# Recurrent mixer: doubling levels on the two diagonal 64x64 blocks of each head, the last level as block substitution on the values

## The chip, the cores and the metric

The kernel runs on one core of one Trainium2 chip. The metric is the device time of one execution in microseconds (us), as the median of several runs. The engines are named as in the profile: PE is TensorE (matrix products; PEld are its weight loads), DVE is VectorE, ACT is ScalarE, POOL is GpSimd, SP is SyncE, which issues DMAs.

## What is computed

One inference step of a trunk of two layers over 128 context tokens and 512 latent tokens (five tiles of 128 tokens), width 1024. Each layer has four parallel mixers, an output projection and a retrieval of experts. The change concerns mixer A, a bidirectional recurrence with 4 heads of 64 channels, once forwards (lane 0) and once backwards (lane 1):

```python
def wkv7_scan(r, w, k, v, kk, a, s0, reverse):
    def step(s, inp):
        r_t, w_t, k_t, v_t, kk_t, a_t = inp
        s_kk = jnp.einsum('bhvk,bhk->bhv', s, kk_t)
        s = (s * w_t[:, :, None, :] - s_kk[..., None] * (kk_t * a_t)[:, :, None, :]
             + v_t[..., :, None] * k_t[..., None, :])
        return s, jnp.einsum('bhvk,bhk->bhv', s, r_t)
    ...
```

The kernel takes 128 tokens at a time. Within a tile each token depends on those before it, which is a triangular system of 128 equations for each head: (I − C) u = b, with C strictly triangular, b the right side from state and values, and u the corrected values (64 columns for a head). Outputs and the next state are products with u.

## The kernel before, in words

The program is a row of stages, each closed by a barrier of all engines: a begin stage (modulation, norm, input projection), then in each layer the recurrent mixer (`stage_rwkv`), the rest of the mixers (`stage_mix`), attention and experts; layer 1 begins with a norm and projection of its own. Every engine has its own instruction stream, and waits are semaphores written out by hand.

`stage_rwkv` walks over `PAIRS`, the list of turns. A turn has a tile that is *solved* and the next tile (of the other lane) that is *prepared*; there are 10 tiles (five steps of two lanes), so the first turn only prepares, nine do both, and the last only solves. The order in which an engine takes the pieces of both is written out in a loop at the end of its block and is the same in each turn.

Preparing a tile has seven parts: low-rank logits (parts 1 and 2), cumulated decays (part 3), scaled keys and queries (part 4), their transposes (part 5), the products of keys and queries (`products`, part 6, line 695; 16 instructions of 64 rows, in banks by the parity of the head), masks (`mask`, line 880), and the start of the inverse (part 7: the transpose `c0` at line 702 and the identity added at lines 934 and 936).

Solving a tile inverts I − C by doubling. `inv` holds the inverse of the diagonal blocks of size 2^j and `invT` its transpose. Level j takes the part `ct` of C that joins two neighbouring blocks (made by POOL's mask at line 858), and does three products over all four heads, each a full 128x128 matrix: `cx` = C·inv (line 712, copied out of PSUM by ACT at line 826), `xcx` = inv·cx (line 721, added to `inv` by DVE at line 949) and `xy` (line 725, added to `invT` at line 952). Levels 1 to 6 join blocks of 2 to 128. Each product of four heads is eight PE instructions, two for a product in fp32. In level 4 the right side b is formed (lines 734 and 736). After level 6 come the products of outputs with state and values (lines 754, 756), the solution u = invT·b (line 744, copied by ACT at line 832), the next state from state and values (764, 765), the transpose `c0` of the prepared tile, and the products with u (771, 775), which DVE keeps at lines 957 and 959.

On PE the solved tile's `cx` of level j stands before part j of the prepared tile, and that before `xcx` and `xy`:

```python
for solved, prepared in PAIRS:
    for j in range(1, 7):
        if solved:
            level_cx(j, *solved)
        if prepared:
            prepare(j, *prepared)
        if solved:
            if j == 4:
                right_side(*solved)
            level_xy(j, *solved)
```

On DVE part j of the prepared tile stands before the adds of level j. The functions that the change touches:

## Time and profile before

| what | value |
|---|---|
| median of 3 runs | 4744.47 us (4742.32 to 4747.49) |
| profiled execution, span from first to last instruction | 4879.1 us (it has no other time of its own on record) |
| PE busy | 4306.5 us, 88% of the span |
| DVE busy | 3358.2 us, 69% |
| POOL busy | 2007.6 us, 41% |
| ACT busy | 911.5 us, 19% |
| mean granted TensorE clock | 0.938 of full speed |

Busy time is the union of an engine's instructions; matrix products are pipelined and their ends are modelled, so a busy PE is not PE at its peak. The profiled execution is longer than the median of the runs, so a saving read from it is to be scaled. Line numbers are those of the kernel before.

### The profile page before, as it was taken

The numbers are of one execution on the slowest core, as the hardware profiler recorded it, in microseconds if no ns is written. First come the engines' busy times: TensorE is split into PE (matmuls) and PEld (weight loads), VectorE is DVE, ScalarE is ACT, GpSimd is POOL, SyncE is SP. The second block draws the span as 40 slices with busy tenths as digits, with TensorE's granted clock in tenths as the row PEclk, the third lists the DMA queues.
The fourth block names the chain that finished last, engine by engine and source line by source line (L and its number), as shares of the span: only waits on it lengthen the run. The fifth ranks groups of instructions, "written<-read, shape, count | busy, mean of one in ns | idle before, by whom it ended". The sixth has DMA issues, their size and how long they took to land. (4 is left out here: it accounts for less than half of the span.)

```text
span 4879.1 us, 50291 instructions
## 1 busy us (share of the span) xinstructions
PE 4306.5 (88%) x17506; PEld 2768.5 (57%) x17506; DVE 3358.2 (69%) x6895; ACT 911.5 (19%) x2261; POOL 2007.6 (41%) x1842
## 2 busy tenths in 40 slices
PE   8989969869877999999979898898689689999998
PEld 3368847434445665666644786564334556666665
DVE  6947665886878697666630676658687777866666
ACT  2112252212441000000010223421125400000000
POOL 0013340654643565544410233326466255554554
PEclk9999969989998999999999998799899899999999
DMA  8700011896888999999941000139698799999999
GB/s 304 243 18 2 1 54 61 310 377 220 322 298 316 408 408 406 404 408 408 407 164 40 6 1 20 35 138 348 267 342 329 271 365 408 408 401 408 408 407 354
DMA packets 390578, 1279.98 MB, mean 262 GB/s; under 512 B 39724, under 2 KB 79780, under 8 KB 387510
## 3 DMA queue, kind: packets, MB, share of 16 engines
q0 software_dynamic: 221184, 805.40, 43.1%
q1 hardware_dynamic: 169144, 471.36, 25.6%
q8 instruction: 142, 2.33, 0.2%
q14 instruction: 108, 0.88, 0.1%
HBM read 1235.01 MB, written 38.99 MB: 261 GB/s over the span
## 5 line engine op out<-in xcount | busy, mean ns | idle before, releaser
L1881 POOL DMA_INDIRECT z<-in_peer_v,experts x768 | 858.5, 1118 | 734.1 <-DVE w L2327 413.6
L1881 POOL DMA_INDIRECT z<-in_peer_u,experts x768 | 812.4, 1058 | 810.3 <-DVE state L2306 474.8
L2225 PE MATMUL ps<-hT,z 128*128 128x256 f32 x4096 | 925.8, 379 | 0.5 <-ACT o L2004 0.5
L2225 PEld LDWEIGHTS ps<-hT,z 128*128 128x128 f32 x4096 | 779.5, 190 | 212.8 <-issue 120.4
L2327 DVE SCALAR_TENSOR_TENSOR w<-z,state,w 128x1024 f32<-128x1024 f32 x508 | 651.4, 1282 | 278.8 <-DMA z<-in_peer_v,experts 252.9
L2306 DVE CUSTOM_DVE_ANT_0 z<-z,o 128x1024 f32<-128x1024 f32 x512 | 624.2, 1223 | 317.1 <-DMA z<-in_peer_u,experts 293.8
L2235 PE MATMUL ps<-w 128*128 128x512 f32 x1360 | 637.7, 613 | 74.6 <-DVE w L2360 64.8
L2246 PE MATMUL ps<-z,o 128*128 128x512 f32 x1024 | 473.2, 613 | 41.6 <-DMA z<-in_peer_v,experts 36.1
L2235 PEld LDWEIGHTS ps<-w 128*128 128x128 f32 x1360 | 260.8, 196 | 361.2 <-issue 269.1
L2015 ACT ACTIVATE w<-ps 128x256 f32<-128x256 f32 x256 | 97.9, 383 | 1726.2 <-PE ps L2225 1570.9
L2235 PE MATMUL ps<-z,w 128*128 128x512 f32 x688 | 324.3, 616 | 47.9 <-DVE w L2360 43.7
L2246 PEld LDWEIGHTS ps<-z,o 128*128 128x128 f32 x1024 | 193.2, 196 | 270.1 <-issue 254.3
L2306 DVE CUSTOM_DVE_ANT_0 z<-z,ps 128x1024 f32<-128x1024 f32 x256 | 304.1, 1209 | 28.3 <-DMA z<-in_peer_u,experts 19.9
L2235 PEld LDWEIGHTS ps<-z,w 128*128 128x128 f32 x688 | 132.7, 197 | 192.4 <-issue 137.3
L2210 PE MATMUL ps<-w,z 128*128 128x128 f32 x1024 | 161.7, 315 | 72.2 <-ACT w L1985 39.4
L848 POOL TENSOR_TENSOR kn<-kn,neg_half 128x4 f32<-128x4 f32 x20 | 20.1, 1007 | 486.0 <-DVE kn L891 457.4
L2210 PEld LDWEIGHTS ps<-w,z 128*128 128x128 f32 x1024 | 152.4, 226 | 116.6 <-issue 116.4
L464 DVE SCALAR_TENSOR_TENSOR o<-gate,cond,o 128x1024 f32<-128x1024 f32 x160 | 192.4, 1277 | 13.8 <-DMA gate<-in_w_mod 13.8
L401 PE MATMUL ps<-w,hT 128*128 128x512 f32 (+1 forms) x480 | 190.0, 554 | 4.1 <-ACT hT L323 4.1
L583 PE MATMUL ps<-w,hT 128*128 128x512 f32 (+1 forms) x480 | 182.8, 544 | 0.9 <-DVE hT L555 0.9
L858 POOL TENSOR_TENSOR w<-w,const 128x512 f32<-128x512 f32 x60 | 86.5, 1448 | 211.2 <-DVE w L880 118.7
L858 POOL TENSOR_TENSOR hT<-hT,const 128x512 f32<-128x512 f32 x60 | 85.5, 1430 | 199.8 <-DVE hT L880 103.7
(455 smaller groups left out, 5831.1 us busy)
## 6 DMA issues: line engine op xcount, KB each, us to landing
z<-in_peer_ut SPq DMA_DIRECT2D x256, 512.0 KB
w<-in_peer_v SPq DMA_DIRECT2D x170, 512.0 KB
z<-in_peer_v SPq DMA_DIRECT2D x86, 512.0 KB
gate<-in_w_mod SPq DMA_DIRECT2D x80, 512.0 KB, 4.5
w<-in_w_in SPq DMA_DIRECT2D x10, 2048.0 KB, 10.3
dense_gates<-z SPq DMA_DIRECT2D x8, 2048.0 KB
dense_gates<-w SPq DMA_DIRECT2D x8, 2048.0 KB
w<-dense_gates SPq DMA_DIRECT2D x16, 1024.0 KB
```

Of the source, the lines that this page charges most:

```text
L401: mm = eng.matmul(m.ps[:, 4 + i % 4, 0:cols], m.hT[:, c, t * P:(t + 1) * P], m.w[n % 2][:, c, 0:cols], start=(c == 0), stop=(c == KC - 1))
L464: eng.scalar_tensor_tensor(total, m.mod_piece[i % BUFFERS], m.cond[:, c, s:s + 1], m.mod_bias if c == 0 else total, ALU.mult, ALU.add).the ...
L583: mm = eng.matmul(m.ps[:, 4 + i % 4, 0:cols], m.hT[:, c, k * P:(k + 1) * P], m.w[n % 2][:, c, 0:cols], start=(c == 0), stop=(c == KC - 1))
L858: eng.tensor_tensor(heads4(m.ct[d][j % 2][:, :]), m.lh[d][:, :].rearrange("p (h k x) -> p h k x", h=4, k=2)[:, :, 0, :], bc(const(m, f"lev ...
L1881: eng.indirect_dma_start(slot, None, at_layer_rows(table), bass.IndirectOffsetOnAxis(ap=m.experts[:, i % 2, k:k + 1], axis=0)).then_inc(lo ...
L2015: eng.activation(m.dense_acts[b % 2], m.ps[:, 6 + u % 2, 0:NT], ACT.Gelu_apprx_tanh).then_inc(unit_kept.sem, unit_kept.one("unit", u))
L2210: mm = eng.matmul(to.rearrange("p (i t) -> p t i", t=SUB)[:, i, :], m.second_onehot[n % 2][:, i, :], m.first_onehot[n % 2][:, i, :], start ...
L2225: mm = eng.matmul(to[:, 0:NT], m.table_u[b % TABLE_U][:, c, :], m.hT[:, c, D0:TOK], start=(c == 0), stop=(c == KC - 1))
L2235: mm = eng.matmul(m.ps[:, 2 * d + n, :], m.dense_acts[b % 2][:, d * P:(d + 1) * P], m.table_v[b % TABLE_V][:, n * 512:(n + 1) * 512], star ...
L2246: mm = eng.matmul(m.ps[:, 4 + n, :], m.diag[:, k % DIAGS, :], row_j[:, n * 512:(n + 1) * 512], start=(k == 0), stop=(k == SLOTS - 1))
L2306: eng.tensor_tensor_reduce(row_j, row_j, h_first_rows if i == 0 else m.h_row, 1.0, 0.0, ALU.mult, ALU.add, m.acts[:, k:k + 1]).then_inc(us ...
L2327: ins = eng.scalar_tensor_tensor(m.row_sum, row_j, m.weight[:, k:k + 1], m.row_sum, ALU.mult, ALU.add)
```

## The change

The system of 128 equations is cut into two halves of 64. The inverse is built only for the two diagonal 64x64 blocks of each head, with levels 1 to 5, so `inv`, `invT`, `ct` and `cx` are 256 columns wide where they were 512: the upper block lies in partitions 0 to 63 and the lower in 64 to 127, side by side for the four heads. Each product over the four heads becomes eight products of 64x64 (16 PE instructions), which alternate between the two halves. Level 6 is gone. In its place the half that comes first in the order of the lane (`EARLY`) is solved, its u is multiplied with the block of C that joins the halves and added to the right side of the other half (`LATE`), and that is solved:

```diff
@@ PE
+                def by_blocks(out, left, right):
+                    for h in range(4):
+                        s = slice(h * HD, (h + 1) * HD)
+                        for r in HALVES:
+                            mm = eng.matmul(out[r, s], left[r, s], right[r, s], start=True, stop=True)
+                    return mm
...
-                    for h in range(4):
-                        s = slice(h * P, (h + 1) * P)
-                        mm = eng.matmul(bank(d, 1)[:, s], m.ct[d][j % 2][:, s], m.inv[d][:, s], start=True, stop=True)
-                    mm.then_inc(pe[d].sem, pe[d].one(f"cx{j}", n))
+                    by_blocks(bank(d, 1), m.ct[d][j % 2], m.inv[d]).then_inc(pe[d].sem, pe[d].one(f"cx{j}", n))
...
-                def solution(d, n):
-                    eng.wait_ge(*act[d]("rhs", n))
-                    eng.wait_ge(*vec[d]("xy6", n))
+                def early_solution(d, n):
+                    r = EARLY[d]
+                    eng.wait_ge(*act[d]("rhs_early", n))
+                    eng.wait_ge(*vec[d]("xy5", n))
                     for h in range(4):
-                        mm = eng.matmul(bank(d, 1)[:, h * HD:(h + 1) * HD], m.invT[d][:, h * P:(h + 1) * P],
-                                        m.rhs[d][:, h * HD:(h + 1) * HD], start=True, stop=True)
-                    mm.then_inc(pe[d].sem, pe[d].one("u", n))
+                        s = slice(h * HD, (h + 1) * HD)
+                        mm = eng.matmul(bank(d, 1)[r, s], m.invT[d][r, s], m.rhs[d][r, s], start=True, stop=True)
+                    mm.then_inc(pe[d].sem, pe[d].one("u_early", n))
+
+                def late_right_side(d, n):
+                    eng.wait_ge(*act[d]("u_early", n))
+                    for h in range(4):
+                        s = slice(h * HD, (h + 1) * HD)
+                        mm = eng.matmul(bank(d, 0)[LATE[d], s], m.lb[d][EARLY[d], h * P + LATE[d].start:h * P + LATE[d].stop], m.u[d][EARLY[d], s],
+                                        start=False, stop=True, skip_group_check=True)
+                    mm.then_inc(pe[d].sem, pe[d].one("rhs_late", n))
+
+                def late_solution(d, n):
+                    r = LATE[d]
+                    eng.wait_ge(*act[d]("rhs_late", n))
...
                     if solved:
                         outputs_of_state_and_values(*solved)
-                        solution(*solved)
+                        early_solution(*solved)
+                    if prepared:
+                        prepare(6, *prepared)
+                    if solved:
+                        late_right_side(*solved)
                         next_state_of_values(*solved)
+                        late_solution(*solved)
                     if prepared:
                         prepare(7, *prepared)
@@ ACT
-                    eng.activation(m.cx[d][:, :], bank(d, 1), ACT.Copy).then_inc(act[d].sem, act[d].one(f"cx{j}", n))
+                    eng.activation(m.cx[d][:, :], bank(d, 1)[:, 0:GW], ACT.Copy).then_inc(act[d].sem, act[d].one(f"cx{j}", n))
...
                     if solved:
-                        solve(*solved)
+                        keep_u(*solved, EARLY[solved[0]], "u_early")
+                        keep_rhs(*solved, LATE[solved[0]], "rhs_late", "rhs_late")
+                        keep_u(*solved, LATE[solved[0]], "u_late")
@@ DVE
-                        o(mask(d, 0))
-                        mask(d, 1).then_inc(vec[d].sem, vec[d].one("masked", n))
+                        o(mask_steps(d, EARLY[d], slice(0, P), slice(0, P)))
+                        mask_steps(d, LATE[d], LATE[d], EARLY[d]).then_inc(vec[d].sem, vec[d].one("masked", n))
...
+                        o(eng.tensor_tensor(heads4(m.ct[d][0]), heads4(m.lb[d])[:, :, EARLY[d]], bc(const(m, f"level{d}", 0, HD), 1, 4), ALU.mult))
+                        mask_outputs(d).then_inc(vec[d].sem, vec[d].one("c0t", n))
...
-                    if j < 6:
+                    if j < 5:
                         eng.wait_ge(*pe[d](f"xcx{j}", n))
-                        eng.tensor_tensor(m.inv[d][:, :], bank(d, 2), m.inv[d][:, :], ALU.add).then_inc(
+                        eng.tensor_tensor(m.inv[d], bank(d, 2)[:, 0:GW], m.inv[d], ALU.add).then_inc(
```

On PE part 6 of the prepared tile (`products`) thereby moves from between `cx` and `xy` of level 6 to between the early solution and the late right side. The matrix of the steps is masked into a tile of its own, `lb`, in two DVE instructions of 64 partitions, and the matrix of the outputs into `lh` in one. POOL's masks are made for levels 1 to 5 on 256 columns. The right side of the early half is copied by ACT in level 5. In the constants the masks of the levels shrink from 7 × 128 to 6 × 64 columns for each lane, an identity of two 64x64 blocks is added, and `iota` moves to the end.

## Rows read from the trace of the kernel before

**Rows 1.** The page: the span, and busy time (share) and instructions of each engine.
```profile
span 4879.1 us, 50291 instructions
PE 4306.5 (88%) x17506; PEld 2768.5 (57%) x17506; DVE 3358.2 (69%) x6895; ACT 911.5 (19%) x2261; POOL 2007.6 (41%) x1842
```

**Rows 2.** Busy times by stretch: us, engines' busy us, granted clock, DMA share, GB/s.
```profile
325.00:585.00 260.00, 247.87 (x1957) 224.63 (x1956) 184.02 (x322) 59.55 (x133) 78.74 (x57) 1.00 0.01 2
...
585.90:612.90 27.00, 23.50 (x191) 21.88 (x190) 8.85 (x16) 4.24 (x8) 6.38 (x5) 1.00 0.00 1
...
399.86:430.81 30.95, 29.50 (x235) 26.70 (x233) 22.16 (x40) 7.14 (x16) 9.63 (x7) 1.00 0.00 1
...
628.00:716.00 88.00, 59.12 (x167) 34.40 (x167) 62.09 (x169) 50.54 (x167) 36.18 (x38) 0.58 0.10 30
```

**Rows 3.** Timeline of a steady turn (start us, us): first products of levels, solution, next turn.
```profile
400.32 1.06 PE L712 MATMUL ps<-hT 128*128 128x128 f32 x8
...
404.00 1.16 PE L712 MATMUL ps<-hT 128*128 128x128 f32 x8
...
408.28 1.16 PE L712 MATMUL ps<-hT 128*128 128x128 f32 x8
...
412.56 1.16 PE L712 MATMUL ps<-hT 128*128 128x128 f32 x8
...
417.28 1.16 PE L712 MATMUL ps<-hT 128*128 128x128 f32 x8 [0.43 <-DVE hT L949]
...
421.06 1.16 PE L712 MATMUL ps<-hT 128*128 128x128 f32 x8
...
427.18 1.08 PE L744 MATMUL ps<-hT,w 128*128 128x64 f32 x8 [0.55 <-DVE w L952]
...
431.27 1.06 PE L712 MATMUL ps<-w 128*128 128x128 f32 x8
```

**Rows 4.** Groups by line, PE, the same turn: count, busy us, mean ns.
```profile
L712 PE MATMUL ps<-hT 128*128 128x128 f32 x48 | 6.9, 286 | 0.6 <-DVE hT L949 0.4
```

**Rows 5.** Timeline of the turn: ACT and DVE.
```profile
397.34 0.38 ACT L832 ACTIVATE w<-ps 128x256 f32<-128x256 f32 x1 [5.16 <-PE ps L744]
...
400.52 0.42 DVE L957 COPY o<-ps 128x256 f32<-128x256 f32 x1 [0.19 <-PE ps L775]
...
401.41 0.60 ACT L826 ACTIVATE hT<-ps 128x512 f32<-128x512 f32 x1 [3.69 <-PE ps L712]
...
403.00 0.17 DVE L891 TENSOR_SCALAR kn<-kn 128x4 f32<-128x4 f32 x1
...
403.26 0.69 DVE L949 TENSOR_TENSOR hT<-ps,hT 128x512 f32<-128x512 f32 x1
...
413.09 0.41 DVE L908 TENSOR_TENSOR w<-ps,w 128x256 f32<-128x256 f32 x1
...
416.20 0.43 DVE L916 TENSOR_TENSOR w<-w 128x256 f32<-128x256 f32 x1
```

**Rows 6.** Timeline: the products of 64 rows, and the weight load after them.
```profile
422.15 2.10 PE L695 MATMUL ps<-w 64*128 64x256 f32 x16
...
424.18 0.97 PEld L725 LDWEIGHTS ps<-w,hT 128*128 128x128 f32 x8 [0.33 <-issue]
```

**Rows 7.** The chain that ended last, in order of time, experts' stage of layer 1.
```profile
3665.51 3.44 PE ps L2246 x8
```

**Rows 8.** Timeline of the turn that only solves: levels 5 and 6, and its last product.
```profile
601.57 1.16 PE L712 MATMUL ps<-hT 128*128 128x128 f32 x8
...
605.36 1.16 PE L712 MATMUL ps<-hT 128*128 128x128 f32 x8
...
612.17 0.66 PE L775 MATMUL ps<-hT,w 128*128 128x128 f32 x4
```

**Rows 9.** Timeline of the stage's start, at the lower clock.
```profile
296.79 3.63 PE L695 MATMUL ps<-w 64*128 64x256 f32 x15 [0.87 <-DVE w L919]
...
305.51 2.08 PE L712 MATMUL ps<-w 128*128 128x128 f32 x8 [1.45 <-DVE w L936]
```

More of the change, by code:

```diff
@@ L77, in constants @@
         levels = []
-        for j in range(7):
+        for j in range(6):
             w = 2 ** j
             first, second = (s, t) if d == 0 else (t, s)
-            levels.append((s // (2 * w) == t // (2 * w)) & (first // w % 2 == 0) & (second // w % 2 == 1))
+            level = (s // (2 * w) == t // (2 * w)) & (first // w % 2 == 0) & (second // w % 2 == 1)
+            levels.append(np.concatenate([level[0:HD, 0:HD], level[HD:P, HD:P]], 0))
         put(f"level{d}", np.concatenate(levels, 1))
@@ L86, in constants @@
     put("blocks", (s // HD == t // HD))
+    put("ident64", (s % HD == np.arange(HD)[None, :]))
     put("iota", np.tile(np.arange(128), (P, 1)))
@@ L628, in bank, with heads_of_banks, product_of_banks @@
             return m.ps[:, 4 * d + k, :]
+        HALVES = [slice(0, HD), slice(HD, P)]
         def heads4(ap):
             return ap.rearrange("p (h x) -> p h x", h=4)
+        def heads_of_banks(ap):
+            return ap.rearrange("p (q par x) -> p par q x", q=2, par=2)
+        def product_of_banks(d, k, r, part, cols):
+            at = slice(part * P + cols.start, part * P + cols.stop)
+            return m.ps[r, 4 * d + 2 * k:4 * d + 2 * k + 2, :].rearrange("p b (q x) -> p b q x", q=2)[:, :, :, at]
         with nc.Block() as block:
@@ L717, in level_xy @@
                     eng.wait_ge(*vec[d](f"xy{j - 1}", n))
-                    if j < 6:
-                        for h in range(4):
-                            s = slice(h * P, (h + 1) * P)
-                            mm = eng.matmul(bank(d, 2)[:, s], m.invT[d][:, s], m.cx[d][:, s], start=True, stop=True)
-                        mm.then_inc(pe[d].sem, pe[d].one(f"xcx{j}", n))
-                    for h in range(4):
-                        s = slice(h * P, (h + 1) * P)
-                        mm = eng.matmul(bank(d, 3)[:, s], m.cx[d][:, s], m.invT[d][:, s], start=True, stop=True)
-                    mm.then_inc(pe[d].sem, pe[d].one(f"xy{j}", n))
+                    if j < 5:
+                        by_blocks(bank(d, 2), m.invT[d], m.cx[d]).then_inc(pe[d].sem, pe[d].one(f"xcx{j}", n))
+                    by_blocks(bank(d, 3), m.cx[d], m.invT[d]).then_inc(pe[d].sem, pe[d].one(f"xy{j}", n))
                 def right_side(d, n):
@@ L738, in right_side @@
                     mm.then_inc(pe[d].sem, pe[d].one("rhs", n))
-                def solution(d, n):
-                    eng.wait_ge(*act[d]("rhs", n))
-                    eng.wait_ge(*vec[d]("xy6", n))
+                def early_solution(d, n):
+                    r = EARLY[d]
+                    eng.wait_ge(*act[d]("rhs_early", n))
+                    eng.wait_ge(*vec[d]("xy5", n))
                     for h in range(4):
-                        mm = eng.matmul(bank(d, 1)[:, h * HD:(h + 1) * HD], m.invT[d][:, h * P:(h + 1) * P],
-                                        m.rhs[d][:, h * HD:(h + 1) * HD], start=True, stop=True)
-                    mm.then_inc(pe[d].sem, pe[d].one("u", n))
+                        s = slice(h * HD, (h + 1) * HD)
[11 more added lines that the diff above has]
+                    eng.wait_ge(*act[d]("rhs_late", n))
+                    for h in range(4):
+                        s = slice(h * HD, (h + 1) * HD)
+                        mm = eng.matmul(bank(d, 1)[r, s], m.invT[d][r, s], m.rhs[d][r, s], start=True, stop=True)
+                    mm.then_inc(pe[d].sem, pe[d].one("u_late", n))
                 def outputs_of_state_and_values(d, n):
@@ L778, in _ @@
                 for solved, prepared in PAIRS:
-                    for j in range(1, 7):
+                    for j in range(1, 6):
                         if solved:
@@ L868, in _ @@
                     if solved:
-                        for j in range(3, 7):
+                        for j in range(3, 6):
                             level(j, *solved)
@@ L971, in _ @@
                             prepare(j, *prepared)
-                        if solved:
+                        if solved and j < 6:
                             level_xy(j, *solved)
@@ L2501, in place @@
     m.kd, m.bd, m.kT_rw, m.cx, m.qT_rw, m.lh, m.mg, m.invT = [], [], [], [], [], [], [], []
-    m.kk, m.tmp, m.kn, m.ends, m.wdT, m.adT = [], [], [], [], [], []
+    m.kk, m.tmp, m.kn, m.ends, m.wdT, m.adT, m.lb = [], [], [], [], [], [], []
     for d in range(2):
@@ L2505, in place @@
         m.dec.append(a[:, 0:1024].rearrange("p (k n) -> p k n", k=4))
[L2506 removed]
+        m.ct.append([a[:, 0:256], a[:, 512:768]])
         m.sg.append(a[:, 1024:1536])
[L2508 removed]
+        m.inv.append(a[:, 1024:1280])
         m.kq.append(a[:, 1536:1792])
```

90 lines of the change are left out of this document (47 added, 43 removed).

## Prediction

> **What bounds the kernel now.** I read the page first: TensorE (PE) is busy 88% of the span of 4879.1 us [rows 1]. That is a mean over ten stages, and the change touches only one kind of them, the recurrent mixer, which runs once in each of the two layers. So I cut the mixer out with the busy times by stretch: in its steady part PE is busy 247.87 of 260 us with the clock granted in full, VectorE (DVE) 184.02, ScalarE (ACT) 59.55 [rows 2]. The stages are separated by a barrier of all engines, so what the mixer loses or gains reaches the end of the program undiminished.
>
> Then the timeline of one turn (a turn solves one tile of one lane while the next tile is prepared; 9 such turns in a layer, one at the start that only prepares and one at the end that only solves). From one first product of level 1 to the next it is 431.27 − 400.32 = 30.95 us. Its pieces are the distances between the first products of the levels: 3.68, 4.28, 4.28, 4.72, 3.78 us for levels 1 to 5, then 6.12 us to the solution and 4.09 us to the next turn [rows 3]. Of these 30.95 us PE is busy 29.50 and DVE 22.16 [rows 2]. The first product of the levels alone holds 6.9 us of PE [rows 4], and there are two more of its form in nearly every level. The reader is to see a chain PE, ACT, PE, DVE in each level, with the other tile's preparation standing in the same queues.
>
> **The change part by part.** *Removed:* level 6 (one product of eight instructions, an ACT copy, a second product, a DVE add), and the half of every level that multiplied zeros. *The width.* A level's copy out of PSUM falls from 512 to 256 columns: 0.60 to 0.38 us on ACT by the row of the same copy at 256; its add from 0.69 to 0.42 on DVE, by a 256-wide read of PSUM [rows 5]. POOL's masks halve; they are already off the path.
>
> *The price on which all hangs* is a set of products. Before it is 8 instructions of 128 columns, 1.06 to 1.16 us [rows 3]; one instruction is 0.286 us long [rows 4], so in a run they start (1.06 − 0.28)/7 = 0.111 us apart. After it is 16 instructions of 64x64, alternating between the upper and the lower half of the array. No row shows a 64x64 tile. Half the columns should start 0.056 us apart within one half. Whether the halves overlap is told by the nearest row, the mixer's own 64-row products: 16 instructions of 256 columns take 2.10 us, though one such instruction costs 0.215 where it has the array alone (half of 3.44/8, at 512 columns [rows 7]); 16 × 0.215 would be 3.4 [rows 6]. So two halves run at once there. I take 8 × 0.056 + 0.27 for the last to end = 0.72 us a set. Bounds: below, 0.45 (the same starts, with the tail of the last product hidden by what follows); above, no overlap, 16 × 0.056 + 0.27 = 1.17; farthest, each instruction as dear as today's, 16 × 0.111 + 0.17 = 1.95. I stand near the 64-row row because it is the same engine, data type and loop.
>
> The row shows two row halves at work at once, in different PSUM banks [rows 6]. The Trainium skill, TensorEngine Tiling (Array Packing), Restrictions and Gotchas, says that different row tiles cannot use the same PSUM bank at the same time, and the new sets put both halves into one bank. By that rule a set would cost 1.17, by the row 0.72; no run here shows it, and it is the second case below.
>
> *Added switches.* Where PE goes from one tile shape to another, the next weights load only when the last product is nearly done: 0.33 us of idle each time, where a run of one shape has none [rows 6]. A turn had 7 such changes and gets 19. At 0.2 to 0.3 us each that is 2.4 to 3.6 us, less where PE waits anyway; it is in the walk.
>
> *Added solution in blocks.* In place of one solution (8 instructions, 1.08 us) come three groups of 8 in a single tile, 8 × 0.056 + 0.27 = 0.72 each, with three ACT copies of 0.38 between. Behind the first wait stand the products of the next tile (2.10), behind the second the state products (about 1.0), behind the third the turn of the step matrix (0.72): each copy is covered by one of them. Without cover the three copies would add 3 × 0.45 = 1.4 us. DVE's masks go from 3 × 0.69 ahead of that turn to 0.69 + 0.42 + 0.42 + 0.69, nearly the same. The constants' load shrinks, but was hidden behind products before the barrier; I price it at nothing, and without cover it is some 2 us twice, a gain.
>
> *The walk of a turn* (each engine's queue in its order, a step starts when its queue and its waits allow, 0.05 us per hop):
> - Level 1: 3.68, unchanged. The add of level 1 stands on DVE behind the kept outputs, the state and the four first steps of the preparation (before, the last of these steps ends at 403.17 and the add starts at 403.26 [rows 5]). Shorter products only wait longer.
> - Level 2: product 0.72, the two narrow products of the preparation with their switches 1.5, second product 0.72, add 0.42, hops: 3.4.
> - Level 3: same form with the decay sums 1.05: 3.2.
> - Level 4: 3.9; here DVE's six steps from L908 to L916 (413.09 to 416.63 before) end last [rows 5].
> - Level 5 to the next turn: PE's queue back to back, with its switches: 0.65 + 1.1 (turns) + 0.65 + 1.5 + 0.65 + 2.06 (products) + 0.64 + 1.1 + 0.75 + 0.65 + 1.7 = 11.45, where 3.78 + 6.12 + 4.09 = 13.99 were.
>
> Sum 25.7 against 30.95: −5.25 a turn. (The old queues, walked so, give 31.7, so the walk is good to about 0.8.) The turn that only solves took 27.0 us [rows 2], its bare level 605.36 − 601.57 = 3.79 [rows 8]; now 0.72 + 0.38 + 0.72 + 0.42 + 0.2 = 2.44. Four levels less 1.2 on average (one has the right side between its products), and from level 5 to the end 612.83 − 601.57 = 11.3 [rows 8] to 9.4: −6.6. Total: 18 × 5.25 + 2 × 6.6 = 107.7. I take off 0.5 us for each of the 18 turns for stretches at the lower clock (next part): 98.7 us against the profiled 4879.1. That execution is longer than the median of the runs, 4744.47; by the ratio 0.972 the gain is 96, so **4648 us**.
>
> **The rivals.**
> 1. *The halves do not overlap.* A set costs 0.45 more. Nine sets of a turn lie on the path (two each in levels 2 to 4, three after); 4.05 less 0.55 that DVE's queue hides in level 4: 29.2 a turn, −1.75; the last turns −1.9 each. Together −35, times 0.972: 4710. For it: both halves write one bank. Against it: the overlap of the 64-row products.
> 2. *Slower: TensorE's clock falls.* A set of 8 at the lower level (1.2 GHz) takes 2.08 us against 1.06, and 15 of the 64-row products 3.63 [rows 9]. In the new turn that is about +0.107 on each of 52 full-width instructions (5.6), +0.4 on nine sets (3.6), +1.6 on the products, +1.6 on logits and sums: some 13 us if the whole turn ran so, against a gain of 5.25. It decides from 40% of the stage on; at 60% the turns lose 2.5 each, 50 in all: 4793. For it: in the stretch behind the mixer PE is busy 59.12 of 88 us, in small groups, and the granted clock is 0.58 there [rows 2]; the new turn has less work for the array in each microsecond. Against it: in the solving turn PE was busy 23.50 of 27.00 us and the clock was 1.00 [rows 2]; the walk leaves PE busy 91%. The Trainium skill, TensorE: Matmul & The Clock Gate, The HAM clock gate, says that throttled is the default state and activity releases it; the two stretches agree with that. By it the mixer with less activity would be the one at risk.
> 3. *Each narrow instruction is as dear as a wide one* (the issue sets the pace, not the columns). A set is 1.95; nine sets on the path +11, the three small groups +1.3, level 1 and the rest +5: 43 a turn, 12.1 more than now; 18 × 12.1 + 2 × 11.5 = 241, times 0.972: 4979. For it: eight 64-column-moving instructions take 1.08 us, as long as 128-column ones [rows 3]. Against: there the weights are still 128 wide.
> 4. *DVE's queue takes over.* DVE's work falls only to about 17.4 us a turn. If masks of half the partitions over strided banks cost double (+1.8), and the adds stand behind the preparation in levels 2 and 3 as in level 1, the turn is 28: −2.9, 4692.
>
> **How the numbers follow.** The forecast 52%; rival 1 20%; rival 2 14%; rival 3 7%; rival 4 7%. The forecast's own range is 4612 to 4690: sets at 0.45 take another 0.9 a turn off, no loss to the clock 0.5, an error of the walk of 0.8 about 14 either way, lower clock in a fifth of the stage +40. The range 4610 to 4760 takes in rivals 1 and 4 and the mild part of rival 2. Faster by over 0.2% (9.5 us, about what a measurement tells from no change): 0.52 + 0.18 + 0.07 + 0.01 = 0.78. Within 0.2%: 0.04, from rivals 1 and 2 mixed. Slower: 0.18.
>
> **What would show it.** Right: sets of 16 in about 0.7 us with pairs of starts close together; copies of 0.38 and adds of 0.42; level 1 still 3.7 and levels 2 to 4 between 3.2 and 3.9; a granted clock near 1.00 in the mixer; a steady turn near 26. Wrong: a set over 1.1 us (rival 1) or near 2 (rival 3), a clock well below 1 in the mixer's stretch (rival 2), or DVE without gaps in levels 2 to 4 (rival 4). What would make it wrong at the root is the price of a set, which no row of this kernel shows.

## The result, and the profile after

The changed kernel takes 4600.05 us (4591.73 to 4602.02, 4 runs) where the one before takes 4745.89: a ratio of 0.9694, 95% interval 0.9681 to 0.9708. That is 145.8 us less; the forecast was 96 less, 4648, and its range began at 4610. The sign was right and so was most of the mechanism; the size was not, and one step, GpSimd's masks called off the path, was wrong.

The page of the changed kernel: span, then busy time, share and instructions of each engine.

```profile
span 4589.9 us, 54671 instructions
...
PE 4124.1 (90%) x19746; PEld 2586.6 (56%) x19746; DVE 3242.7 (71%) x6875; ACT 895.9 (20%) x2281; POOL 1934.8 (42%) x1822
```

Against [rows 1] the two spans are 289 us apart, twice what the medians say. The next three fences tell why: busy times by stretch (columns as in [rows 2]), first the mixers of the two layers, then the two expert stages. The kernel before:

```profile
280.86:613.94 333.08, 302.48 (x2320) 272.29 (x2320) 221.75 (x392) 71.37 (x160) 95.85 (x70) 0.96 0.01 3
2682.99:3016.68 333.69, 302.68 (x2320) 272.45 (x2320) 221.69 (x392) 72.65 (x161) 95.77 (x70) 0.96 0.01 3
807.28:2477.96 1670.68, 1470.68 (x5038) 903.46 (x5038) 1220.13 (x2612) 258.19 (x627) 844.45 (x788) 0.95 0.92 353
3210.14:4875.31 1665.17, 1466.69 (x5038) 901.31 (x5038) 1219.40 (x2612) 258.36 (x627) 861.75 (x788) 0.95 0.92 355
```

The changed kernel, with its steady stretch and one steady turn at the end:

```profile
280.10:539.80 259.70, 228.76 (x3440) 192.73 (x3440) 164.74 (x382) 62.77 (x170) 51.07 (x60) 0.95 0.02 4
2532.05:2791.93 259.88, 228.84 (x3440) 192.57 (x3440) 164.73 (x382) 64.05 (x171) 51.07 (x60) 0.95 0.02 4
732.09:2328.01 1595.92, 1448.32 (x5038) 888.68 (x5038) 1218.72 (x2612) 259.19 (x627) 859.59 (x788) 0.97 0.95 369
2984.47:4586.06 1601.59, 1459.46 (x5038) 897.73 (x5038) 1219.20 (x2612) 258.97 (x627) 863.32 (x788) 0.96 0.95 369
320.00:520.00 200.00, 186.93 (x2868) 158.48 (x2864) 136.52 (x318) 51.61 (x140) 42.49 (x50) 1.00 0.02 3
376.66:400.44 23.78, 22.17 (x344) 18.78 (x344) 16.33 (x39) 6.33 (x17) 5.12 (x6) 1.00 0.01 2
```

And the expert stages in the fourth experiment below, whose code there is that of before:

```profile
801.23:2399.59 1598.36, 1456.45 (x5038) 892.18 (x5038) 1219.23 (x2612) 259.26 (x627) 858.40 (x788) 0.97 0.95 369
3126.61:4725.03 1598.42, 1454.67 (x5038) 894.36 (x5038) 1219.78 (x2612) 259.23 (x627) 842.01 (x788) 0.97 0.95 370
```

The mixers lose 333.08 − 259.70 and 333.69 − 259.88, 147.2 us together: as much as the whole gain of the medians. Of the other 142, 138 lie in the experts of that one execution of before, which moved 353 and 355 GB/s where the two others move 369 and 370. The granted clock in the mixer's steady part is 1.00, as before.

One steady turn of the changed kernel, TensorE, then ScalarE, then VectorE (timeline: start us, us). L727 is the helper that issues all sets of the levels, so a level is known by its place: those at 376.66, 379.93, 383.00, 386.05, 389.35 are the first products of levels 1 to 5, and 400.44 is level 1 of the next turn.

```profile
376.66 0.68 PE L727 MATMUL ps<-hT 64*64 64x64 f32 x16
378.03 0.30 PE L675 MATMUL ps<-const,z 128*64 128x128 f32 x1 [0.69 <-DVE state L1006]
...
379.93 0.68 PE L727 MATMUL ps<-hT 64*64 64x64 f32 x16 [0.42 <-DVE hT L996]
380.54 0.70 PE L682 MATMUL ps<-o 64*128 64x256 f32 x2
...
381.79 0.68 PE L727 MATMUL ps<-hT,w 64*64 64x64 f32 x16
382.31 0.63 PE L727 MATMUL ps<-w,hT 64*64 64x64 f32 x16
383.00 0.68 PE L727 MATMUL ps<-hT 64*64 64x64 f32 x16
...
386.05 0.68 PE L727 MATMUL ps<-hT 64*64 64x64 f32 x16
...
389.35 0.68 PE L727 MATMUL ps<-hT 64*64 64x64 f32 x16
...
393.08 0.67 PE L761 MATMUL ps<-hT,w 64*64 64x64 f32 x8
...
400.44 0.68 PE L727 MATMUL ps<-w 64*64 64x64 f32 x16
...
377.39 0.38 ACT L863 ACTIVATE hT<-ps 128x256 f32<-128x256 f32 x1 [2.67 <-PE ps L727]
...
379.46 0.42 DVE L996 TENSOR_TENSOR hT<-ps,hT 128x256 f32<-128x256 f32 x1
...
384.24 0.83 DVE L952 SCALAR_TENSOR_TENSOR w<-w,rows 128x256 f32<-128x256 f32 x1
...
387.55 0.43 DVE L962 TENSOR_TENSOR w<-z,w 128x256 f32<-128x256 f32 x1
...
395.82 1.15 DVE L926 TENSOR_TENSOR w<-ps,const 64x512 f32<-64x512 f32 x2 [3.68 <-PE ps L710]
```

A turn is 400.44 − 376.66 = 23.78 us for 30.95 in [rows 3]. A set of 16 takes 0.68 us, as long as the 8 of the early solution (L761) in one half alone: the halves run at once. The next set of the same shape follows after 382.31 − 381.79 = 0.52, one of another shape after 0.61.

### The profile page after: what moved, and what is told of

It is laid out like the page before. It is cut to its first block and busy times, and to the rows that moved or that the text cites. A ratio compares the mean times of both kernels' runs of the same rounds, so it can differ in the third digit from the quotient of the medians.

```text
span 4589.9 us, 54671 instructions
## 1 busy us (share of the span) xinstructions
PE 4124.1 (90%) x19746; PEld 2586.6 (56%) x19746; DVE 3242.7 (71%) x6875; ACT 895.9 (20%) x2281; POOL 1934.8 (42%) x1822
## 5 line engine op out<-in xcount | busy, mean ns | idle before, releaser
L1928 POOL DMA_INDIRECT z<-in_peer_u,experts x768 | 826.5, 1076 | 748.5 <-DVE state L2353 434.4
L2293 PE MATMUL ps<-z,o 128*128 128x512 f32 x1024 | 463.6, 604 | 30.3 <-DMA z<-in_peer_v,experts 15.2
L403 PEld LDWEIGHTS ps<-w,hT 128*128 128x128 f32 x480 | 86.5, 192 | 102.4 <-issue 98.0
L585 PEld LDWEIGHTS ps<-w,hT 128*128 128x128 f32 x480 | 86.9, 190 | 96.8 <-issue 95.7
```

The source lines that it names most:

```text
L403: mm = eng.matmul(m.ps[:, 4 + i % 4, 0:cols], m.hT[:, c, t * P:(t + 1) * P], m.w[n % 2][:, c, 0:cols], start=(c == 0), stop=(c == KC - 1))
L585: mm = eng.matmul(m.ps[:, 4 + i % 4, 0:cols], m.hT[:, c, k * P:(k + 1) * P], m.w[n % 2][:, c, 0:cols], start=(c == 0), stop=(c == KC - 1))
L1928: eng.indirect_dma_start(slot, None, at_layer_rows(table), bass.IndirectOffsetOnAxis(ap=m.experts[:, i % 2, k:k + 1], axis=0)).then_inc(lo ...
L2293: mm = eng.matmul(m.ps[:, 4 + n, :], m.diag[:, k % DIAGS, :], row_j[:, n * 512:(n + 1) * 512], start=(k == 0), stop=(k == SLOTS - 1))
```

## Experiments

From its third turn on every mixer in the table repeats its turn to 0.03 us, unless the clock falls. (Two exceptions: the third turn of layer 1 is 0.14 us longer in the kernel before and 0.19 in run 4.) A turn is taken from one start of the preparation's first transposes to the next; the mixers are the two stages together, from the profile. The turn tells more than the total: what a profile's span holds outside the mixers, where no edit reaches, lies anywhere between 4065 and 4079 us in the changed kernel and the fifteen runs.

| run | median us | ratio to before (95%) | steady turn us | mixers us |
|---|---|---|---|---|
| before | 4745.89 | 1 | 30.95 | 666.8 |
| changed | 4600.05 | 0.9694 (0.9681 to 0.9708) | 23.78 | 519.6 |
| 1 halves in sequence | 4657.8 | 0.9818 (0.9803 to 0.9833) | 25.88 | 570.8 |
| 2 bare copies | 4628.87 | 0.9759 (0.9745 to 0.9774) | 24.44, others 26.2 to 27.3 | 550.5 |
| 3 sixth mask back | 4604.86 | 0.9704 (0.969 to 0.9717) | 24.43 | 529.0 |
| 4 before, short sixth mask | 4733.43 | 0.9975 (0.9966 to 0.9984) | 30.42 | 657.0 |
| 5 wide levels, substitution | 4698.19 | 0.9898 (0.9883 to 0.9914) | 28.47 | 618.5 |
| 6 products earlier | 4590.24 | 0.9671 (0.9658 to 0.9684) | 23.59 | 516.6 |
| 7 VectorE's order | 4594.83 | 0.9689 (0.9675 to 0.9702) | 23.63 | 516.3 |
| 8 both orders | 4595.55 | 0.9673 (0.9659 to 0.9687) | 23.44 | 521.5 |
| 9 adds at 512 | 4627.67 (one run) | | 25.22 | 550.8 |
| 10 copies at 512 | 4594.05 (one run) | | 23.78 | 525.3 |
| 11 both orders, norm later | 4588.67 | 0.9677 (0.9663 to 0.9691) | 23.02 | 514.0 |
| 12 VectorE's order, norm later | 4587.41 | 0.967 (0.9657 to 0.9683) | 23.22 | 509.1 |
| 13 bare copies, filled | 4612.79 | 0.972 (0.9705 to 0.9735) | 24.62 | 535.1 |
| 14 as 11, last turn filled | 4587.93 | 0.9663 (0.9649 to 0.9676) | 23.02 | 507.8 |
| 15 as 12, last turn filled | 4586.7 | 0.9666 (0.9653 to 0.9679) | 23.21 | 512.5 |

**1. Do the halves overlap, and does the order matter?**

```diff
-                    for h in range(4):
-                        for r in HALVES:
+                    for r in HALVES:
+                        for h in range(4):
```

> The changed kernel with the eight instructions of the upper half of every set ahead of the eight of the lower half, the same instructions otherwise. Theory A (the two halves run at once because neighbouring instructions go to different halves): the set loses its overlap, 16 starts 0.058 us apart, 0.93 us in place of 0.47 from its first start to the next set's; 14 sets and the turn of the step matrix in a turn, of which 9 to 15 lie on the path, so 4.1 to 6.5 us a turn and some 6 us for the turn that only solves: 4685 to 4730 us. Theory B (the overlap does not hang on the order, or a set's length is not what counts): 4600 us, sets still 0.68.

The turn is 2.10 us longer, theory A in kind, but half of what its low end said, and the time lies between the two theories. The first product of a level in its timeline:

```profile
409.80 0.96 PE L727 MATMUL ps<-w 64*64 64x64 f32 x16
```

0.96 us, not the 1.17 of two halves one after the other. Its 16 starts form two rows, and the second row, the lower half, begins 0.287 us after the first, while three of the upper's eight are still to start: TensorE itself runs ahead into the other half. So the overlap is real, and the alternation is worth 0.28 us a set; nine sets by that are 2.5.

**2. What do the covers of the new copies hide?**

```diff
                         outputs_of_state_and_values(*solved)
-                        early_solution(*solved)
                     if prepared:
                         prepare(6, *prepared)
                     if solved:
+                        early_solution(*solved)
                         late_right_side(*solved)
+                        late_solution(*solved)
                         next_state_of_values(*solved)
-                        late_solution(*solved)
```

> The changed kernel with the products of the next tile ahead of the early solution and the state products behind the late solution, so that the copies of the early u and of the late right side have nothing in front of the wait. Theory A (TensorE's queue sets the end of the turn, as the prediction's walk has it): two copies of 0.45 us uncovered in each of 18 turns, 16 us: 4616. Theory B (VectorE's queue from the masks behind the products to the add of level 1 ends last): the products come 0.6 us earlier and take that queue with them, which pays for most of the two gaps: 4594 to 4606.

TensorE waits 0.47 us at each of the two copies and the turn at full clock is 0.66 longer: theory A in kind, partly paid for as B says. But the time rises by 29 us, not the 12 of 18 such turns. Busy times of two stretches of layer 0:

```profile
420.00:425.00 5.00, 4.07 (x42) 3.36 (x39) 3.56 (x7) 1.13 (x3) 0.96 (x1) 0.96 0.02 3
425.00:430.00 5.00, 5.00 (x42) 4.43 (x42) 1.60 (x6) 0.00 (x0) 0.83 (x1) 0.50 0.00 0
```

After a stretch with waits the granted clock goes to 0.50, the level of 1.2 GHz, and turns of 26.2 to 27.3 us stand among those of 24.44, which have the same waits at the full clock. That is the fall of rival 2, one step away from the kernel that did not show it.

**3 and 4. Is GpSimd off the path?** The sixth mask is put back beside the changed kernel, its result unread; and in the kernel before it is cut to one head.

```diff
+                def spare(d, n):
+                    eng.wait_ge(*pe[d]("cx4", n))
+                    both = m.lb[d].rearrange("p (k x) -> p k x", k=2)
+                    eng.tensor_tensor(m.dec[d].rearrange("p (k y) n -> p k (y n)", k=2)[:, :, 256:512], both, both, ALU.mult).then_inc(
+                        pool[d].sem, pool[d].one("level6", n))
```

> The changed kernel with one more instruction of GpSimd at the place and of the width that the mask of level 6 had (512 columns, behind the first product of level 4); its result is not read. Theory A (GpSimd's mask holds up the step of VectorE that scales the queries, 1.38 us before and 0.43 after, and this is why level 4 came out at 3.30 us and not at 3.9): that step 1.2 to 1.4 us again, level 4 3.9 to 4.2, the turn 0.6 to 0.9 longer, 4611 to 4617 us. Theory B (GpSimd is off the path, as the prediction said, and level 4 is short by its narrow sets and adds): the step at 0.43, 4600 us.

```diff
+                    k = 1 if j == 6 else 4
-                    eng.tensor_tensor(heads4(m.ct[d][j % 2][:, :]),
+                    eng.tensor_tensor(heads4(m.ct[d][j % 2][:, :])[:, 0:k, :],
...
```

> The kernel before with the mask of level 6 made for one head of four (128 columns for 512; the other three heads keep the mask of level 4 there, so this leaves part of the computation out). Theory A (the mask holds up VectorE): L913 at 0.45 to 0.7 us in place of 1.38, level 4 from 4.72 to about 4.15 us, 10 us less in all: 4736. Theory B (GpSimd is off the path): 4746.

The timelines of three kernels, first the mask and then VectorE's step that ran beside it: before (L913 scales the queries),

```profile
413.87 1.56 POOL L858 TENSOR_TENSOR hT<-hT,const 128x512 f32<-128x512 f32 x1 [2.82 <-PE ps L712]
...
414.32 1.38 DVE L913 TENSOR_TENSOR w<-z,w 128x256 f32<-128x256 f32 x1
```

the changed kernel with the mask back,

```profile
386.74 1.13 POOL L907 TENSOR_TENSOR hT<-hT 128x512 f32<-128x512 f32 x1 [2.04 <-PE ps L727]
...
387.00 1.15 DVE L968 TENSOR_TENSOR w<-w 128x256 f32<-128x256 f32 x1
```

and before with the short mask (L913 is L914 there).

```profile
410.74 0.74 POOL L859 TENSOR_TENSOR hT<-hT,const 128x128 f32<-128x128 f32 x1 [2.82 <-PE ps L712]
...
411.20 0.57 DVE L914 TENSOR_TENSOR w<-z,w 128x256 f32<-128x256 f32 x1
```

In each, a step of VectorE with both inputs in SBUF that starts under the mask ends 0.27 to 0.29 us after the mask does; alone it takes 0.43 (L962 above). In the third run it was the step ahead of the queries that was caught, since the mask came a little earlier. The mask costs the changed turn 0.65 (24.43 for 23.78), and cutting it gives the old turn 0.53 (30.42 for 30.95). In the third run all of that stands in level 4, which now ends on a wait for VectorE's add:

```profile
385.96 0.68 PE L727 MATMUL ps<-hT 64*64 64x64 f32 x16
...
389.91 0.68 PE L727 MATMUL ps<-hT 64*64 64x64 f32 x16 [0.71 <-DVE hT L1003]
```

It takes 389.91 − 385.96 = 3.95 us, for 3.30 in the changed kernel. Theory A stands twice by the turn; by the total the third run (4604.86) is below theory A's 4611 to 4617, though its mixers are 9.4 us longer. The Trainium skill, SBUF — State Buffer, Who interferes with whom, states that a VectorE instruction with two SBUF inputs contends with a GpSimd instruction that reads SBUF, and calls the shared port pair an exclusive lock. The three timelines agree, with the step's end 0.27 to 0.29 us behind the mask's.

Level 3 shows the same, in the kernel before and then in the changed one (the step there is L952 above, 0.83 us):

```profile
409.59 1.45 POOL L858 TENSOR_TENSOR hT<-hT,const 128x512 f32<-128x512 f32 x1 [2.88 <-PE ps L712]
...
409.95 1.37 DVE L903 SCALAR_TENSOR_TENSOR w<-w,rows 128x256 f32<-128x256 f32 x1
```

```profile
383.84 0.95 POOL L901 TENSOR_TENSOR hT<-hT,const 128x256 f32<-128x256 f32 x1 [1.83 <-PE ps L727]
```

Both steps end 0.28 us after their mask. In run 9, where the mask falls on the step ahead, this one takes 0.43. So the change halved a second hold-up of VectorE, and 0.4 us of it is still there; what that is worth in the turn no run parts (TensorE waits 0.13 us at the end of level 3).

**5, 9 and 10. Which part brings what?** The substitution alone on the kernel before, with 128x128 levels; then in the changed kernel wide adds, and wide copies.

```diff
-                    for j in range(1, 7):
+                    for j in range(1, 6):
...
-                        solution(*solved)
+                        early_solution(*solved)
+                    if prepared:
+                        prepare(6, *prepared)
+                    if solved:
+                        late_right_side(*solved)
                         next_state_of_values(*solved)
+                        late_solution(*solved)
...
+                        mm = eng.matmul(bank(d, 1)[r, s], m.invT[d][r, h * P + r.start:h * P + r.stop], m.rhs[d][r, s], start=True, stop=True)
```

```diff
-                        eng.tensor_tensor(m.inv[d], bank(d, 2)[:, 0:GW], m.inv[d], ALU.add).then_inc(
+                        eng.tensor_tensor(m.sg[d], bank(d, 2), m.sg[d], ALU.add).then_inc(
...
-                    eng.tensor_tensor(m.invT[d], bank(d, 3)[:, 0:GW], m.invT[d], ALU.add).then_inc(
+                    eng.tensor_tensor(m.invT2[d], bank(d, 3), m.invT2[d], ALU.add).then_inc(
```

```diff
-                    eng.activation(m.cx[d][:, :], bank(d, 1)[:, 0:GW], ACT.Copy).then_inc(act[d].sem, act[d].one(f"cx{j}", n))
+                    eng.activation(m.kT_rw[d][:, :], bank(d, 1), ACT.Copy).then_inc(act[d].sem, act[d].one(f"cx{j}", n))
```

The wide tiles `sg`, `invT2` and `kT_rw` begin where `inv`, `invT` and `cx` begin.

> The kernel before with the block substitution alone: five levels in products of 128x128 as before, 512 columns, then early solution, late right side and late solution in 64x64 blocks, in the new order. It parts the gain between the missing level and the narrow sets. Theory A (as the rows have it): from level 5 on the turn takes 11.9 us for 13.99, and level 4 loses 0.57 because the mask of level 6 is gone: 2.6 us of the turn's 7.2, about 3 in the turn that only solves, 4693 us; the narrow sets then bring the other 4.6 a turn. Theory B (three solution groups with their copies eat up the missing level): 4735 to 4746, and the narrow sets bring all.

> The changed kernel with VectorE's adds of the levels at 512 columns, as before the change; the added columns are read by nothing. It prices the narrow adds alone. Theory A (the adds lie on the path, and level 1 came out at 3.27 us and not at 3.68 since its add is narrow): 0.27 us more in levels 1 and 2, and one or two adds' worth in levels 3 and 4, where VectorE works without a gap: a turn of 24.9 to 25.4 us for 23.78, 4620 to 4630. Theory B (TensorE's products hide them, as the prediction had it for level 1): 23.8, 4600.

> The changed kernel with ScalarE's copies of the first product of each level at 512 columns, as before the change; the added columns are read by nothing. Theory A (a copy ends behind a part of the preparation in each level, so 0.22 us more of it is hidden): the turn 23.8 us, only the turn that solves alone 1.1 us longer in each layer, 4602. Theory B (the copies lie on the path): 1.1 us more in every turn, 24.9, 4622.

Theory A in all three, by the turn (runs 9 and 10 are single executions): the missing level takes 2.48 us off it, 0.53 of that by its mask; wide adds put 1.44 back; wide copies nothing, only 0.86 in the last turn of each layer. (The rest of the 5.7 us by which that run's mixers are longer lies at the start of layer 1, see the last section.) If the parts add up, 7.17 − 2.48 − 1.44 = 3.25 remain for the narrow sets and the narrower masks together; no run parts these two. In the ninth run the add of level 1 is

```profile
408.81 0.68 DVE L996 TENSOR_TENSOR w<-ps,w 128x512 f32<-128x512 f32 x1
```

where it took 0.42 above.

**6, 7, 8, 11, 12. What bounds the new turn?** The changed timeline has TensorE waiting for VectorE at the first transposes (0.69) and at level 2 (0.42).

```diff
-                    if solved:
-                        outputs_of_state_and_values(*solved)
-                        early_solution(*solved)
                     if prepared:
                         prepare(6, *prepared)
                     if solved:
+                        early_solution(*solved)
+                        outputs_of_state_and_values(*solved)
                         late_right_side(*solved)
...
-                    eng.tensor_copy(m.o[:, tile_of(n, d), d * GW:(d + 1) * GW], bank(d, 2)[:, 0:GW]).then_inc(vec[d].sem, vec[d].one("y_kept", n))
                     for q in range(2):
                         ins = eng.scalar_tensor_tensor(m.state[d][:, q, :], bank(d, 3)[:, q * P:(q + 1) * P],
...
+                    eng.tensor_copy(m.o[:, tile_of(n, d), d * GW:(d + 1) * GW], bank(d, 2)[:, 0:GW]).then_inc(vec[d].sem, vec[d].one("y_kept", n))
...
-                        if prepared:
+                        if prepared and j > 1:
                             prepare(j, *prepared)
                         if solved and j < 6:
                             level_xy(j, *solved)
+                        if prepared and j == 1:
+                            prepare(j, *prepared)
...
+                    if solved:
+                        level(3, *solved)
                     if prepared:
                         norm(*prepared)
                     if solved:
-                        for j in range(3, 6):
+                        for j in range(4, 6):
```

The first edit, on TensorE, is that of runs 6, 8 and 11; the second and third, on VectorE, of 7, 8, 11 and 12; the last, on GpSimd, of 11 and 12. (Runs 14 and 15 below are built on 11 and 12.)

> The changed kernel with one move on TensorE: products of the next tile ahead of the early solution, and outputs of state and values behind it, where they cover the copy of the early u. Theory A (from the products on VectorE's queue, 8 us without a gap up to the add of level 1, ends last): the products start 1.5 to 1.9 us earlier, and TensorE's waits of the changed turn (0.26 at the turn of the step matrix, 0.69 at the first transposes of the preparation, 0.41 at level 2) go: 1.0 to 1.4 us a turn, 4575 to 4582 us. Theory B (TensorE's own work bounds the turn): 4600.

> The changed kernel with two moves on VectorE: the new state kept ahead of the outputs, and the four first steps of the preparation behind the adds of level 1. Theory A (VectorE's queue ends last there): TensorE's wait at the first transposes falls from 0.69 to about 0.35 us and that at level 2 from 0.41 to about 0, 0.4 to 0.75 us a turn: 4586 to 4593 us. Theory B: 4600.

> The moves of the two runs before together. Theory A: once the products are early VectorE has slack, and its own order is worth little more: 4570 to 4580 us, TensorE busy over 97% of a turn of 22.3 to 22.6 us. Theory B (both theories of the runs before fail): 4600. If the waits at the first transposes do not hang on the products, the sum of both gains: 4562 to 4570.

> The kernel of the run with both orders, and on GpSimd the norm of the next tile behind the mask of level 3. Theory A (the wait of 0.71 us at level 3 is what ate the two moves: GpSimd's masks stood behind a norm that VectorE now feeds later): that wait goes, a turn of 22.7 to 22.8 us for 23.78 in the changed kernel and 23.43 in the run before; the mixers 17 to 19 us shorter than the changed kernel's, 4581 to 4583, if the granted clock holds. Theory B (the wait moves on once more): 23.3 to 23.5, 4593 to 4597. Theory C (less work for TensorE in each microsecond, and the granted clock falls, as in the run with bare copies): single turns 2 to 3 us longer at a clock below 0.9, 4600 and more.

> The kernel of the run with VectorE's two moves alone, and the same move on GpSimd; the products stand where the change put them. Theory A (the two moves were worth 0.75 us, hidden by the wait of 0.71 at level 3): a turn of 22.9 to 23.0 us for 23.63, 4585. Theory B: 23.6, 4595. Theory C as in the run beside it: turns at a clock below 0.9.

Runs 6, 7 and 8 all miss theory A: 0.19 us a turn, not 1.0 to 1.4; 0.15, not 0.4 to 0.75; and both together 23.44, not 22.3 to 22.6. The sixth run's timeline:

```profile
415.06 2.07 PE L710 MATMUL ps<-hT 64*128 64x256 f32 x16 [0.26 <-DVE hT L967]
...
420.84 0.50 PE L777 MATMUL ps<-w 64*64 64x64 f32 x5
421.13 0.27 PE L718 MATMUL ps<-const,hT 64*64 64x64 f32 x1
421.18 0.22 PE L777 MATMUL ps<-w 64*64 64x64 f32 x1
421.23 0.22 PE L718 MATMUL ps<-const,hT 64*64 64x64 f32 x1
...
424.75 0.30 PE L675 MATMUL ps<-const,z 128*64 128x128 f32 x1 [0.55 <-DVE state L1005]
```

The wait at the first transposes (0.55 still, for 0.69) hangs on the end of TensorE's own last products, since VectorE keeps outputs and state behind them, not on the masks; the products now wait 0.26 for the keys instead. In the seventh run the two moves are eaten by a new wait at level 3. One of TensorE's waits in 47 us (in total, times, longest; the other lane has the same):

```profile
PE ps L727 <- POOL w L901: 0.7, 1, 0.7
```

GpSimd's mask of level 3 stood behind the norm, which VectorE fed later. With the norm behind that mask the turn falls to 23.22, and to 23.02 with the products' move: theory A of the last two in kind, 0.2 to 0.3 short in size. But run 11's mixers are only 5.6 us shorter than the changed kernel's, not 17 to 19. From the last tile's first transposes to the end of the stage it takes 46.8 and 46.4 us for 42.9, with a lower clock at the end: theory C, in the last turn alone. Run 8 shows the same (46.7 and 46.6), run 12 does not (42.6).

**13, 14, 15. Is it TensorE's waits that lower the clock?** Products that nothing reads go into TensorE's waits: two in each turn of the bare-copies kernel, three in the last turn of the others.

```diff
+                def filler(d):
+                    eng.matmul(bank(d, 2)[:, GW:2 * GW], ident, const(m, f"level{d}", 0, GW), start=False, stop=True, skip_group_check=True)
...
                         early_solution(*solved)
+                        filler(solved[0])
                         late_right_side(*solved)
+                        filler(solved[0])
                         late_solution(*solved)
```

```diff
                             prepare(j, *prepared)
+                        elif j in (2, 3, 5):
+                            if j == 2:
+                                eng.wait_ge(*vec[0]("y_kept", STEPS - 1))
+                            eng.matmul(bank(0, 3)[:, 0:GW], ident, const(m, "level0", 0, GW), start=True, stop=True)
```

> The kernel with bare copies, and in each of its two bare waits a product of 128x128 by 256 columns whose result nothing reads (0.43 us of TensorE each, in waits of 0.47). Theory A (the granted clock falls in that kernel because TensorE waits): no turn at a lower clock after the first two of a layer; all turns 24.4 to 25.0 us, where they were 24.4 to 28.8; with 0.1 to 0.5 us of switches in each turn the two mixers together 530 to 540 us for 550.5, 4608 to 4618 for 4629, with more work than before. Theory B (the clock falls there for another reason): the same turns of 26 to 27 us, and the products come on top: 551 to 560, 4629 to 4640.

> The kernel with both orders and the later norm; in the turn that only solves, levels 2, 3 and 5 get a product of 128x128 by 256 columns, whose result nothing reads, in the wait for the copy. Theory A: the granted clock, 0.84 and 0.50 in the last 20 us of the mixer of layer 0, stays at 1.00 there; that turn is some 2 to 4 us shorter; mixers 507 to 511 us together for 514.0, 4582 to 4586. Theory B: the clock falls all the same, 514 or more, 4589.

> The same products in the kernel with VectorE's order and the later norm, whose last turns kept the full clock in both layers. Theory A: there is nothing to win: mixers 509 to 510 us for 509.1, 4587. Theory B (the products cost time for themselves): up to 0.6 us more in each layer, 4588.

Theory A. With more work the bare-copies kernel has no turn above 24.62 us after the second, and its mixers take 535.1 for 550.5. It is not the busy share of a whole turn that counts. A steady turn of run 9, and then one of run 2 at the full clock, before the first fall:

```profile
406.02:431.23 25.21, 22.16 (x344) 18.77 (x345) 18.52 (x39) 6.21 (x17) 4.90 (x6) 1.00 0.01 3
```

```profile
355.20:379.64 24.44, 22.16 (x344) 18.77 (x344) 16.43 (x39) 6.21 (x17) 5.12 (x6) 1.00 0.04 7
```

TensorE has the same 22.16 us of work in both and more idle time in run 9, whose steady turns all keep 1.00. What differs is where the idle time stands: in run 2, 0.94 us of it lies between the three solution groups. That the place decides is argued from this, not tested apart. The end of layer 0's mixer in the eleventh run, and then in the fourteenth:

```profile
520.00:530.00 10.00, 8.78 (x124) 7.86 (x120) 1.82 (x5) 1.53 (x4) 0.00 (x0) 0.84 0.01 2
530.00:536.00 6.00, 5.53 (x28) 5.11 (x28) 0.00 (x0) 0.75 (x2) 0.00 (x0) 0.50 0.00 0
```

```profile
520.00:530.00 10.00, 9.26 (x156) 7.87 (x155) 2.12 (x5) 1.74 (x5) 0.67 (x1) 1.00 0.01 3
530.00:536.00 6.00, 3.43 (x31) 2.92 (x28) 1.03 (x3) 0.96 (x3) 0.22 (x1) 0.99 0.00 0
```

The last turn keeps the full clock and the mixers are 6.2 us shorter. In the fifteenth there was no fall to cure. Its mixers are longer by 3.5: the first two turns of layer 1 met the full clock later (25.59 and 26.13 us for 24.12 and 24.57, 3.0 us), and the last turns are 0.2 us longer each, the price of the products themselves, which is theory B. The Trainium skill, TensorE: Matmul & The Clock Gate, The HAM clock gate, has throttled as the default that activity lifts; runs 13 and 14 agree.

The fourteenth run is the best version by the mixers, 507.8 us for 519.6, with a ratio to before of 0.9663 against 0.9694. That is one profiled execution of each. By the total alone, runs 11, 12, 14 and 15 cannot be told apart.

## Why the prediction missed

Right: the stage and its barrier (147.2 us in the mixers, 145.8 by the medians), the halves at once, copies at 0.38 and adds at 0.42, the masks of half the partitions at no double price (1.15 us for the two), the copies of the solution covered by other work (run 2 takes the covers away), PE as the engine that mostly sets the turn. Rivals 1 and 3 are out by the set of 0.68. Rival 4 is out by the turn of 23.78 and the price of the masks; its sign did show, as VectorE has no gap from 381.90 to 389.76 in levels 2 to 4, and levels 1, 3 and 4 end on its add. The bank rule of the Trainium skill, TensorEngine Tiling (Array Packing), Restrictions and Gotchas, would by the prediction's estimate have made a set 1.17; here two diagonal 64x64 tiles wrote disjoint partitions of one bank at once, and the measurement decides. Rival 2 did not come in this kernel, but the clock does fall in kernels near it (runs 2, 8, 11).

The forecast took 98.7 us off the profile; the mixers lost 147.2. The steps behind the missing 48.5:

| step | forecast us | measured us | over 18 turns, us |
|---|---|---|---|
| level 1 | 3.68 | 3.27 | 7.4 |
| level 2 | 3.4 | 3.07 | 5.9 |
| level 3 | 3.2 | 3.05 | 2.7 |
| level 4 | 3.9 | 3.30 | 10.8 |
| level 5 to the next turn | 11.45 | 11.09 | 6.5 |
| rounding of the sum to −5.25 | | | 1.3 |
| lower clock, 0.5 a turn | 9.0 | none after the second turn | 9.0 |
| last turns, twice | −6.6 | −7.43 | 1.7 |
| the first two turns of each layer, beyond a steady one | none | −1.35 and −1.63 | 3.0 |
| sum | | | 48.3 |

- **Level 4, the largest term**, failed at "POOL's masks halve; they are already off the path". As engine time that was true. But the mask of level 6 held up one of the six steps of VectorE that the prediction itself named as the last to end. Runs 3 and 4 give 0.65 and 0.53 us for it; the term missed 0.60. With such a mask back, level 4 takes 3.95, the forecast's 3.9.
- **Level 1** failed at "unchanged": the add that ends the level falls from 0.69 to 0.42 itself, though the same text had priced that earlier. With wide adds (run 9) level 1 takes 3.53 for 3.27, and the adds' width is worth 1.44 us a turn. The other 0.15 of the 0.41 goes by "Shorter products only wait longer": in the kernel before, the add at 403.26 came right behind the end of the second product, 402.06 + 1.16 = 403.22. In the changed kernel it starts 0.08 us after VectorE's last step has started, for 0.26 before. No run tests this part.

```profile
402.06 1.16 PE L721 MATMUL ps<-hT,w 128*128 128x128 f32 x8
```

- **Sets and switches** (levels 2, 3, 5) were sized too dear: a set with its switch is 0.61 and one without 0.52, where 0.65 to 0.72 were taken; the two narrow products of the preparation take 381.79 − 380.54 = 1.25, where 1.5 were.
- **The clock**: 9.0 us were taken off for stretches that the kernel did not have.
- **The scale** of 0.972 was wrong in kind: the profiled execution of before was long almost wholly in the experts, so a saving in the mixer was not to be scaled. That cost 2.8 us.

All lean to one side. The walk had shown its lean: laid over the old queues it gave 31.7 for 30.95. The prediction entered this as "an error of the walk of 0.8 about 14 either way"; taken off as a bias, it is 13.5 us over 18 turns, and with the unscaled sum the forecast would have been some 4632, still 32 too long.

## What to carry to other kernels

Where the profile shows two lengths of VectorE steps of one shape (0.43 and 1.38), look for the GpSimd instruction under it before calling GpSimd off the path. A model laid over the old kernel that comes out long is to be corrected by that much (here 13.5 of the missing 48.5 us), and a long profiled execution is to be located by stage before anything is scaled with it. When TensorE loses work, look at the granted clock of the stretches with waits: here a product thrown away in a wait was cheaper than the wait where the clock had fallen, and cost 0.2 us a last turn where it had not.

## What the runs showed of the hardware beyond that

- TensorE starts products out of program order when they use different halves of the array: in the first run the lower half begins after five of eight starts of the upper (0.287 us), and in the sixth the turn of the step matrix (L718) starts between the instructions of the late solution (L777), as the timeline above shows.
- At the start of each mixer the granted clock is low (0.53 over the first turn of layer 0 in the changed kernel), and when it rises differs between executions: the second turn of layer 1 took 25.09 us in the changed kernel, 29.23 in run 10, whose steady turn is the same. Such a difference is as large as what most of the later edits bring, and the stages outside the mixers add their 4065 to 4079.
